# First units that wait chunk by chunk, the last two sparse heads over seven gate units, and six-tile splits

**Trace summary.** The page is one execution under the profiler, slowest core; times in us unless marked ns, Lnnn a source line. Parts: engine busy times, 40 slices in busy tenths (PEclk is TensorE's granted clock), DMA queues, the critical chain, the costliest instruction groups (busy, mean ns, idle before and its releaser), DMA issues.

```text
span 2634.8 us, 51788 instructions
## 1 busy us (share of the span) xinstructions
PE 2538.1 (96%) x20012; PEld 2472.0 (94%) x20012; DVE 1458.0 (55%) x2211; ACT 1177.0 (45%) x1663; POOL 133.1 (5%) x176
## 2 busy tenths in 40 slices
PE   6999999989999999999999999999999989999997
PEld 4999999989999999999999999999998979999996
DVE  4666424764565555545544556555554456755645
ACT  4555313443454444334333445545544445655542
POOL 2000210000001000000000001000000100000002
PEclk9999979999999999999999999999999989999998
DMA  6556754446666566666666656544443545545552
GB/s 181 163 161 164 189 145 124 112 112 176 175 184 179 169 185 189 178 178 188 186 173 183 182 161 176 168 135 143 131 141 98 170 106 145 160 129 143 144 153 71
DMA packets 806842, 411.79 MB, mean 156 GB/s; under 512 B 48132, under 2 KB 802624, under 8 KB 806464
## 3 DMA queue, kind: packets, MB, share of 16 engines
q1 hardware_dynamic: 803216, 397.47, 54.3%
q0 software_dynamic: 2944, 10.49, 1.3%
q10 hardware_dynamic: 576, 2.36, 0.2%
HBM read 408.17 MB, written 2.10 MB: 156 GB/s over the span
## 4 chain that ended last, share of the span: by engine, by line
PE 86%; DVE 5%; issue 4%; ACT 3%; POOL 0%; DMA 0%; DVEq 0%; ACTq 0%; SPq 0%; POOLq 0%
PE ps_unit L245 25%; PE ps_unit L247 25%; PE ps_unit L246 25%; DVE w_lo L232 2%; ACT w_hi L225 1%; PE ps_score L533 1%; PE ps_score L950 1%; PE ps_out L794 0%; POOL work L301 0%; PE ps_norm L794 0%; DVE work L2320 0%; DVE work L327 0%; PE ps_score L578 0%; DVE g_buf L1177 0%; PE ps_score L579 0%
## 5 line engine op out<-in xcount | busy, mean ns | idle before, releaser
L232 DVE TENSOR_TENSOR w_lo<-raw,w_hi 128x1024 fp32r<-128x1024 f32 (+1 forms) x764 | 899.2, 1218 | 252.0 <-ACT w_hi L225 251.6
L225 ACT ACTIVATE w_hi<-raw 128x1024 fp32r<-128x1024 f32 (+1 forms) x764 | 776.0, 1047 | 451.5 <-PE ps_unit L247 450.4
L245 PE MATMUL ps_unit<-b_hi,w_hi 128*128 128x256 f32 (+1 forms) x3184 | 912.0, 286 | 11.1 <-DVE w_lo L232 5.9
L247 PE MATMUL ps_unit<-b_hi,w_lo 128*128 128x256 f32 (+1 forms) x3184 | 906.6, 285 | 0.0
L246 PE MATMUL ps_unit<-b_lo,w_hi 128*128 128x256 f32 (+1 forms) x3184 | 905.2, 284 | 0.0
L245 PE MATMUL ps_unit<-a_hi,w_hi 128*128 128x256 f32 (+2 forms) x2832 | 820.0, 290 | 24.1 <-DVE w_lo L232 8.4
L246 PE MATMUL ps_unit<-a_lo,w_hi 128*128 128x256 f32 (+2 forms) x2832 | 809.7, 286 | 0.0
L247 PE MATMUL ps_unit<-a_hi,w_lo 128*128 128x256 f32 (+2 forms) x2832 | 809.2, 286 | 0.0
L245 PEld LDWEIGHTS ps_unit<-b_hi,w_hi 128*128 128x128 f32 x3184 | 602.7, 189 | 17.4 <-DVE b_lo L291 5.6
L247 PEld LDWEIGHTS ps_unit<-b_hi,w_lo 128*128 128x128 f32 x3184 | 603.3, 189 | 0.0
L246 PEld LDWEIGHTS ps_unit<-b_lo,w_hi 128*128 128x128 f32 x3184 | 600.5, 189 | 0.7
(11 more groups left out here) (380 smaller groups left out, 1679.6 us busy)
## 6 DMA issues: line engine op xcount, KB each, us to landing
raw<-in_w_in SPq DMA_DIRECT2D x152, 512.0 KB, 4.8
raw<-in_attn_w_in SPq DMA_DIRECT2D x96, 512.0 KB, 4.6
raw<-in_gla_w_in SPq DMA_DIRECT2D x96, 512.0 KB, 4.5
raw<-in_w_ffn_gate SPq DMA_DIRECT2D x88, 512.0 KB, 4.8
raw<-in_w_ffn_up SPq DMA_DIRECT2D x88, 512.0 KB, 4.4
raw<-in_w_ffn_down SPq DMA_DIRECT2D x64, 512.0 KB, 4.6
raw<-in_w_out SPq DMA_DIRECT2D x32, 512.0 KB, 4.6
raw<-in_attn_w_out SPq DMA_DIRECT2D x32, 512.0 KB, 4.8
```

Of the source, the lines that this page charges most:

```text
L225: act.activation(hi[:, b % 4, 0:size], raw[:, b % 8, 0:size], ACT.Copy)\
L232: dve.tensor_tensor(lo[:, b % 4, 0:size], raw[:, b % 8, 0:size], hi[:, b % 4, 0:size], ALU.subtract).then_inc(lo_ready, 1)
L245: pe.matmul(dst, wh, xh[:, k0 + k, 0:N], start=start and k == 0, stop=False)
L247: mm = pe.matmul(dst, wl, xh[:, k0 + k, 0:N], start=False, stop=stop and k == kb - 1)
```

**Timings so far.**

| what | value |
|---|---|
| time, median of 3 runs (lowest to highest) | 2632.51 us (2631.51 to 2637.77) |
| profiled execution, its own time | 2636.62 us |
| span of the profile | 2634.8 us |
| granted TensorE clock, mean | 0.978 |
| PE busy | 2538.1 us, 96% |
| DVE, ACT, POOL busy | 55%, 45%, 5% |
| DMA | 411.79 MB, mean 156 GB/s |
| L232, low part of a block, x764 | mean 1218 ns |
| L225, high part of a block, x764 | mean 1047 ns |
| chain that ended last | PE 86%, DVE 5%, issue 4%, ACT 3% |

**Computes.**

```python
# first block
xn = rms(x, norm_attn)
(fq, fk, fv, f_logit, nq, kc, vc, ksl, vsl, kw, vw, nsa_gate, gate_a, gate_b) = split(xn @ w_in)
o_a = fox_attention(...)      # 8 heads of 128, with decay
o_b = nsa_attention(...)      # 8 heads: compressed + selected + window branch ("sparse heads")
merged = sigmoid(gate_a) * (o_a @ w_up_fox) + sigmoid(gate_b) * (o_b @ w_up_nsa)
x = x + merged @ w_out
hn = rms(x, norm_ffn)
x = x + (silu(hn @ w_ffn_gate) * (hn @ w_ffn_up)) @ w_ffn_down        # width 5632
# second block, on h = [meta, x]
y = rmsnorm(h, pre_norm[0]); h = h + rmsnorm(attention_mixer(y), post_norm[0])   # 16 heads, rope, gate
y = rmsnorm(h, pre_norm[1]); h = h + rmsnorm(gla_mixer(y), post_norm[1])         # 4 heads, 2 directions
return h[:, 16:]
```

**Patch.** A stage's first unit (`mm_first`) waits for the input chunks of its first block only, then for the last two chunks one by one. The last projection runs the first blocks of two units, then the second blocks of both in halves (`mm_half`), and the loads are reordered to match. Heads 6 and 7 take the gaps behind gate units 0, 2, 3, 4 and 5. ACT and DVE split six tiles of a block instead of eight in the third down projection; in the other two the number stays eight.

```diff
-        def mm_block(..., start=True, stop=True, late=None):
+        def mm_block(..., start=True, stop=True, late={}):
             for k in range(kb):
-                if late and k == late[0]:
-                    pe.wait_ge(late[1], late[2])
+                for sem_, value in late.get(k, ()):
+                    pe.wait_ge(sem_, value)
...
+        def mm_half(pe, U, h, xh, xl, k0, dst, k1, k2):
+            b = 2 * U + h
+            pe.wait_ge(lo_ready, b + 1)
+            for k in range(k1, k2):
+                wh, wl = hi[:, b % 4, k * P:(k + 1) * P], lo[:, b % 4, k * P:(k + 1) * P]
+                pe.matmul(dst, wh, xh[:, k0 + k, 0:T], start=False, stop=False)
+                pe.matmul(dst, wh, xl[:, k0 + k, 0:T], start=False, stop=False)
+                mm = pe.matmul(dst, wl, xh[:, k0 + k, 0:T], start=False, stop=k == HB - 1)
+            if k2 == HB:
+                mm.then_inc(block_done, 1)
+
+        def mm_first(pe, U, n, xh, xl, ready, c0, N=T, kb=HB):
+            dst = psU[U % 2][:, 0:N]
+            pe.wait_ge(ready, c0 + kb)
+            mm_block(pe, U, 0, n, 0, xh, xl, 0, dst, N, kb, stop=False)
+            late = {0: [(ready, c0 + 2 * kb - 2)], kb - 2: [(ready, c0 + 2 * kb - 1)],
+                    kb - 1: [(ready, c0 + 2 * kb)]}
+            mm_block(pe, U, 1, n, 0, xh, xl, kb, dst, N, kb, start=False, late=late)
...
         def pe_second(pe):
-            pe.wait_ge(c_lo, 48)
...
-                    unit(2)
+                    if j:
+                        unit(2)
+                    else:
+                        mm_first(pe, ga_unit(0, 2), 0, BH, BL, c_lo, 32, TM)
...
-            dst = psU[U_GO % 2][:, 0:T]
-            for h in range(2):
-                pe.wait_ge(gl_lo, 2 + 2 * h)
-                mm_block(pe, U_GO, h, 4, 0, AH, AL, 8 * h, dst, T, start=h == 0, stop=h == 1)
-            for s in range(1, 4):
+            dst = [psU[(U_GO + s) % 2][:, 0:T] for s in range(2)]
+            pe.wait_ge(gl_lo, 2)
+            mm_block(pe, U_GO, 0, 0, 0, AH, AL, 0, dst[0], T, stop=False)
+            pe.wait_ge(evacuated, U_GO)
+            mm_block(pe, U_GO, 1, 0, 0, AH, AL, 0, dst[1], T, stop=False)
+            pe.wait_ge(gl_lo, 3)
+            for s in range(2):
+                mm_half(pe, U_GO + 1, s, AH, AL, HB, dst[s], 0, HB // 2)
+            pe.wait_ge(gl_lo, 4)
+            for s in range(2):
+                mm_half(pe, U_GO + 1, s, AH, AL, HB, dst[s], HB // 2, HB)
+            for s in range(2, 4):
                 mm_unit(pe, U_GO + s, 4, 0, AH, AL)
...
-            mm_unit(pe, U_GATE, 4, 0, AH, AL)
-            pe.wait_ge(nq_q, 4)
-            nsa_scores(pe, 6, 1, 0)
-            mm_unit(pe, U_GATE + 1, 4, 0, AH, AL)
-            nsa_turn(pe, 6)
-            nsa_scores(pe, 7, 1, 1)
-            mm_unit(pe, U_GATE + 2, 4, 0, AH, AL)
-            pe.wait_ge(na_vc, 4)
-            nsa_values(pe, 6, 0)
-            nsa_turn(pe, 7)
-            mm_unit(pe, U_GATE + 3, 4, 0, AH, AL)
-            nsa_values(pe, 7, 1)
-            with pe.Fori(1, 5) as i:
+            for m in range(8):
+                mm_unit(pe, U_GATE + m, 0, 0, AH, AL)
+                if m == 0:
+                    pe.wait_ge(nq_q, 4)
+                    nsa_scores(pe, 6, 1, 0)
+                elif m == 2:
+                    nsa_turn(pe, 6)
+                    nsa_scores(pe, 7, 1, 1)
+                elif m == 3:
+                    pe.wait_ge(na_vc, 4)
+                    nsa_values(pe, 6, 0)
+                elif m == 4:
+                    nsa_turn(pe, 7)
+                elif m == 5:
+                    nsa_values(pe, 7, 1)
+            with pe.Fori(2, 5) as i:
...
-            pe.wait_ge(up_lo, 16)
-            with pe.Fori(0, 4) as i:
+            mm_first(pe, U_OUT, 4, AH, AL, up_lo, 0)
+            for s in range(1, 4):
+                mm_unit(pe, U_OUT + s, 4, 0, AH, AL)
+            with pe.Fori(1, 4) as i:
...
                         if norm and s == 0:
+                            mm_first(pe, ug, 4, BH, BL, c_lo, 16)
                             pe_norm(pe, 1, T)
...
-                    pe.wait_ge(c_lo, 32)
                     hidden(0, True)
...
-                pe.wait_ge(ff_lo, h0 + n_h)
-                with pe.Fori(0, 4) as i:
+                mm_first(pe, ud, 4, AH, AL, ff_lo, h0, kb=n_h // 2)
+                for s in range(1, 4):
+                    mm_unit(pe, ud + s, 4, 0, AH, AL, kb=n_h // 2)
+                with pe.Fori(1, 4) as i:
...
-                        split_hi(act, ud + s + 1, 4, i)
+                        split_hi(act, ud + s + 1, 4, i, P * (HB if last and s == 3 else n_h // 2))
...
-                        split_lo(dve, U + 1, 4, i)
+                        split_lo(dve, U + 1, 4, i, P * (HB if last and s == 3 else n_h // 2))
```

More of the change, by code:

```diff
@@ L233, in split_lo, with mm_block @@
                                   hi[:, b % 4, 0:size], ALU.subtract).then_inc(lo_ready, 1)
-        def mm_block(pe, U, h, n, i, xh, xl, k0, dst, N, kb=HB, w=P, start=True, stop=True, late=None):
+        def mm_block(pe, U, h, n, i, xh, xl, k0, dst, N, kb=HB, w=P, start=True, stop=True, late={}):
             b = 2 * U + h
@@ L1171, in y_evac @@
         def y_evac(dve, U0, i, s, N):
-            done(dve, U0 + s, 4, i)
+            if isinstance(i, int) and i == 0 and s == 0:
+                dve.wait_ge(block_done, 2 * U0 + 3)
+            else:
+                done(dve, U0 + s, 4, i)
             dve.tensor_copy(ch(y, 4 * i + s, N), psU[(U0 + s) % 2][:, 0:N]).then_inc(evacuated, 1)
@@ L1196, in sp_second @@
             sp.dma_start(con2, const[:, N_K:N_K + N_K2]).then_inc(s_con, 16)
[L1198 to L1201, removed]
             for j in range(GQ_KV + 1):
@@ L1237, in sp_second @@
             gla(GLA_H, heads=False)
-            chunks(U_GO, w_go, 0)
+            for h in range(2):
+                for s in range(2):
+                    load_block(sp, U_GO + h, s, 0, 0, w_go[:, h * HB:(h + 1) * HB, P * s:P * (s + 1)])
+            for s in range(2, 4):
+                load_unit(sp, U_GO + s, 4, 0, w_go, P * s)
+            with sp.Fori(1, 4) as i:
+                for s in range(4):
+                    load_unit(sp, U_GO + s, 4, i, w_go, P * s + 4 * P * i)
         def pe_second(pe):
-            pe.wait_ge(c_lo, 48)
             for j in range(GQ_KV + 1):
@@ L1275, in pe_second @@
             mm_block(pe, U_AO + 1, 0, 0, 0, AH, AL, HB, dst[0], TM, start=False,
-                     late=(HB - 2, aq_lo, GQ_KV))
+                     late={HB - 2: [(aq_lo, GQ_KV)]})
             mm_block(pe, U_AO + 1, 1, 0, 0, AH, AL, HB, dst[1], TM, start=False)
@@ L1510, in dve_second @@
                     split_lo(dve, U_AO + s + 1, 4, 0)
-                if s == 0:
-                    dve.wait_ge(block_done, 2 * U_AO + 3)
                 y_evac(dve, U_AO, 0, s, TM)
@@ L1597, in dve_second, with y_slot @@
             gla(GLA_H, heads=False)
-            def y_slot(i, last):
+            def y_slot(i, last=False):
                 for s in range(4):
@@ L1603, in y_slot @@
                     y_evac(dve, U_GO, i, s, T)
-            looped(dve, 4, y_slot)
+            y_slot(0)
+            with dve.Fori(1, 3) as i:
+                y_slot(i)
+            y_slot(3, True)
             dve_norm(dve, 5, T)
@@ L1891, in hidden @@
                     for s in range(4):
-                        mm_unit(pe, ug + s, 4, i, BH, BL)
                         if norm and s == 0:
+                            mm_first(pe, ug, 4, BH, BL, c_lo, 16)
                             pe_norm(pe, 1, T)
+                        else:
+                            mm_unit(pe, ug + s, 4, i, BH, BL)
                 if h0 == 0:
-                    pe.wait_ge(c_lo, 32)
                     hidden(0, True)
@@ L2034, in _ @@
                 pair(i)
[L2035 to L2045, removed]
+            for m in range(8):
+                split_hi(act, U_GATE + m + 1, 0, 0)
+                if m == 0:
+                    nsa_exp(act, 6)
+                elif m == 2:
+                    nsa_copy_a(act, 6)
+                elif m == 3:
+                    nsa_exp(act, 7)
+                    nsa_out_hi(act, 6)
+                elif m == 4:
+                    nsa_copy_a(act, 7)
+                elif m == 5:
+                    nsa_out_hi(act, 7)
+            with act.Fori(2, 5) as i:
                 for s in range(4):
@@ L2079, in _, with down @@
                     hidden(i)
-                with act.Fori(0, 4) as i:
+                def down(i, last=False):
                     for s in range(4):
-                        split_hi(act, ud + s + 1, 4, i)
+                        split_hi(act, ud + s + 1, 4, i, P * (HB if last and s == 3 else n_h // 2))
                         if h0 == PASSES[-1][0]:
@@ L2086, in _ @@
                             act_square(act, 32 + s + 4 * i, s % 2, 4 * i + s, TM)
+                with act.Fori(0, 3) as i:
+                    down(i)
+                down(3, True)
```

(26 more changed lines are left out.)

**After the run.** Change in run time: -1.4%.

| | before | changed |
|---|---|---|
| median of 4 runs (lowest to highest) | 2634.6 us (2631.51 to 2637.77) | 2599.11 us (2596.57 to 2602.72) |
| ratio, with its 95% interval | | 0.9856 (0.9842 to 0.987) |
| profiled execution: its time, span | 2636.62, 2634.8 us | 2598.55, 2596.7 us |
| granted clock, mean | 0.978 | 0.982 |
| L232, mean of one | 1218 ns | 1209 ns |

A forecast was written before the change was run, and what follows sets the result against it. PE, busy for 96% of the span, was taken to bound the kernel, so gaps in front of it count. Gains of 15.6 + 7.7 + 7.3 + 1 = 31.6 us, less 1 us, gave 2602 us (2595 to 2611 us in 8 of 10 cases).

The forecast's parts named there:

- First units: Starts of six stages: closed waits for the last input chunk, 15.6 us, nearly all of it gained.
- gaps that would come back as waits for low parts of weights: Deduction from the summed gains: 1 us for closed gaps reappearing as waits for low parts.
- Heads 6 and 7: Gate stage: one more unit between scores and transposes hides 6.1 us of waits; clock worth another 1.6 us; together 7.7 us.
- Third down projection: Splits of 768 instead of 1024 columns take a unit from 4.79 to 4.3 us, 7.3 us over 15.
- Last projection: PE waits 4.9 us; second unit's first block fills 2.8 us, later waits leave 1 us gained.
- The sum: Whole kernel: 15.6 + 7.7 + 7.3 + 1 = 31.6 us gained, less 1 us for returning gaps; 2602 us.

**Why the prediction was right, and where a step of it missed.**

PE was busy for 96% of the span, so gaps in front of PE, and its clock behind them, were all that the change could gain. The main cause of the measured gain (2634.6 to 2599.1 us, 35.5 us) is that six stages no longer begin with PE waiting for the last input chunk: with those waits alone put back, the changed kernel took 2617.1 us, 18.0 us more. Next come the shorter splits in the third down projection (with eight tiles again 2606.7 us, 7.6 us more) and the spread of heads 6 and 7 (6.2 us in its stage).

- **First units.** I forecast 15.6 us, the sum of the waits of before, and took off 1 us for gaps that would come back as waits for low parts of weights. The mechanism was right: PE runs through all six starts, and no gap came back there. The size was not: with the waits put back, gaps of 13.4 us lengthened their six stages by 21.1 us in the profiled execution, as the clock was at 1.2 GHz for 3.4 us behind four of them (1.7 us each); the median time rose by 18.0 us. I had counted the clock only behind the 4.1 us wait of head 6 and not looked at what it did behind gaps of 2 to 3 us. The kernel before had it too, behind two of its six gaps: the change took 21.0 us out of the six stages, apart from the shorter splits (7.7 us), for gaps of 15.6 us. The first feed-forward stage, for one, lost 3.8 us for a gap of 2.1, with a granted clock of 0.72 behind it (PE windows of the kernel before: us, PE busy, granted clock, DMA share, GB/s):

```profile
872.00:878.00 6.00, 4.46 (x38) 1.00 0.65 189
878.00:884.00 6.00, 5.47 (x33) 0.72 0.66 192
884.00:892.00 8.00, 8.00 (x67) 1.00 0.18 53
```

  Behind the start of the second down projection, a gap of 2.5 us, the clock was at half for 6.8 us, and that stage lost 5.7 us. Behind the other four gaps (2.5 to 3.1 us) it stayed at full.

  The Trainium skill (TensorE: Matmul & The Clock Gate, Part 1) says that the array runs at 1.2 or 2.4 GHz by how busy it has lately been, and that where the change falls depends on a phase that does not start with the kernel. The traces agree: only the two levels are seen, and of three gaps of 2.5 us in the kernel before, one is followed by the lower level and two are not. The same page's advice on idle gaps (section Why this matters for your kernels) would have let gaps of 2.0 and 2.1 us pass; with the waits put back, their stages grew by 3.9 and 3.8 us, and the measurement decides.

- **Heads 6 and 7.** Forecast 7.7 us: 6.1 us of waiting and 1.6 us of half clock. The stage became 6.5 us shorter, and with the old order put back 6.2 us longer. The wait (6.2 us) and the clock (3.4 us at half, 1.7 us) came back as forecast; the term was about a fifth too large, since the spread left some waiting of its own. In the changed kernel 0.3 us of the heads' wait remain in the stage, and 0.9 us of a wait for a low part is new there, which accounts for 1.2 of the 1.7 us between 7.9 and 6.2; the rest is open.
- **Third down projection.** Splits of six tiles instead of eight were to bring the loop of ACT and DVE below PE's time: forecast 7.3 us, from 4.79 to 4.3 us a unit. Measured 4.27 us a unit, and 7.7 us in the stage when undone. The splits became a fifth shorter (two low parts 1.88 us instead of 2.36) and not a quarter as assumed; that was enough, because below 4.27 us PE sets the pace. I had listed two high parts in the loop but took one off; the trace shows one, with two low parts.
- **Last projection.** Running the first blocks of two units ahead of the last input was to gain 1 us; this step missed its sign. The stage took 119.1 us instead of 118.2, and 118.4 with the old order put back: the pair loses 0.7 us. The forecast had named both waits that replace the one of 4.9 us, that for the third block's low part and that for unit 2's, but sized them too small. They took 3.3 and 2.0 us, together 0.4 us more than what they replace, and the half clock behind them (about as long in all as with the old order) fell nearly all on working time.
- **The sum.** By stage the change is worth about 34 us (21.1 + 7.7 + 6.2 - 0.7, each from undoing that part in one profiled execution), against the 30.6 us forecast and the 35.5 us measured. The rest is within what the kernel's unchanged parts vary by: up to the sparse gates the profiled executions differ by 6.8 us, following how long the clock is at half there. The forecast was 3.7 us short by stage: the first units gave 5.5 us more than I had put down for them, the third down projection 0.4 us more, and the 1 us taken off was not lost there; the heads and the pair gave 1.5 and 1.7 us less. That the total came so close is in part luck, as these misses offset each other.

**What to carry to other kernels.**

Where one engine bounds the kernel, a stage that begins by waiting for its whole input may start on the chunks that are there, as six stages did here; compare the work in those chunks with the wait. Price a gap of the matrix engine by its length and by the granted clock of the microseconds behind it, since two short gaps can cost as much as one long one. Before pairing two units to fill a wait, follow who makes the next block's operand, and in what order that engine works.

**What the runs showed of the hardware.**

With the six waits put back, gaps of TensorE of 2.0 to 2.3 us were followed by 3.4 us at half clock in four cases (granted clock 0.66 over 5 us), and gaps of 2.2 and 2.5 us in the same run were not. In the kernel before it was two of six: 3.4 us behind a gap of 2.1 us and 6.8 us behind one of 2.5 us, and nothing behind gaps of 2.5, 2.5, 2.8 and 3.1 us; of the two waits for the heads there, the one of 4.1 us was followed by 3.4 us at half and the one of 2.0 us by none. Which of them it hits changes from kernel to kernel: behind the start of the third down projection the clock was 1.00 in the kernel before, with a gap of 2.5 us, and 0.66 with the waits put back, with 2.3 us. Stages with the same code and the clock at full repeat to 0.1 us from kernel to kernel (92.4 us for the up-projections between the gates and the output projection in all six kernels, 183.0 us for the first hidden stage and 90.6 us for the output projection in all four kernels that start them without a gap). The part up to the sparse gates, which nobody edited and which has gaps, took 558.3, 558.9 and 558.3 us with 44.4, 44.4 and 47.8 us at half clock, 560.8 and 562.5 with 54.6, and 565.1 with 61.4: a spread of 6.8 us that grows with the time at half clock, and as large as what one of the edits is worth. So a part of a change is better priced by its stage than by the kernel's time.
